# Expert weights loaded in 1 MB transfers of 8 KB per partition instead of 2 MB transfers of 16 KB

**Profiler page.** The page is one execution under the profiler, slowest core; times in us unless marked ns, Lnnn a source line. Parts: engine busy times, 40 slices in busy tenths (PEclk is TensorE's granted clock), DMA queues, the critical chain, the costliest instruction groups (busy, mean ns, idle before and its releaser), DMA issues.

```text
span 1401.1 us, 31043 instructions
## 1 busy us (share of the span) xinstructions
PE 1234.3 (88%) x12281; PEld 593.1 (42%) x12282; DVE 507.6 (36%) x1200; ACT 215.4 (15%) x436; POOL 309.3 (22%) x412
## 2 busy tenths in 40 slices
PE   7989988999879988797889799997988677799887
PEld 6864547975633333242333233432433222233333
DVE  1236865642523333233233233432333322233322
ACT  3135545232100000000000000000000000000000
POOL 3000016300022222222222222322222222132223
PEclk9999999899989999899989999999999988899999
DMA  5221010239689999999999999999999999998991
GB/s 186 66 75 60 31 61 1 62 109 391 239 339 369 416 417 418 418 418 415 417 418 416 416 368 389 414 411 419 418 418 416 416 422 423 419 416 357 419 420 32
DMA packets 63059, 446.08 MB, mean 318 GB/s; under 512 B 12624, under 2 KB 33048, under 8 KB 38448
## 3 DMA queue, kind: packets, MB, share of 16 engines
q1 hardware_dynamic: 46272, 424.58, 73.2%
q0 software_dynamic: 15600, 16.81, 5.6%
q10 hardware_dynamic: 1152, 4.19, 0.7%
HBM read 435.11 MB, written 14.81 MB: 321 GB/s over the span
## 4 chain that ended last, share of the span: by engine, by line
DMA 48%; PE 36%; DVE 6%; issue 5%; ACT 2%; POOL 1%; SPq 1%; POOLq 1%; DVEq 1%; ACTq 0%
DMA BDN<-in_expert_b_down 20%; DMA XG<-hn_scratch,IDXC 18%; PE PS L601 18%; PE PS L952 10%; DMA out<-Y,IDXS 9%; PE PS L965 3%; PE PSC L601 3%; DVE XT L1288 2%; POOL IDXC L368 1%; DVE GU L1297 1%; DMA W<-in_w_in 1%; SPq L199 1%; ACT Y L590 0%; DVEq L1334 0%; PE PS L750 0%
## 5 line engine op out<-in xcount | busy, mean ns | idle before, releaser
L952 PE MATMUL PS<-W,XT 128*32 128x512 f32 x5184 | 601.1, 617 | 124.9 <-DVE XT L1288 116.9
L952 PEld LDWEIGHTS PS<-W,XT 128*32 128x32 f32 x5184 | 167.5, 113 | 518.1 <-issue 398.6
L965 PE MATMUL PS<-W,AT 128*32 128x256 f32 x5184 | 294.6, 379 | 1.2 <-DVE AT L1308 1.2
L601 PE MATMUL PS<-W 128*128 128x512 f32 (+7 forms) x994 | 265.9, 427 | 2.5 <-issue 0.7
L965 PEld LDWEIGHTS PS<-W,AT 128*32 128x32 f32 x5184 | 168.5, 110 | 146.7 <-issue 47.9
L601 PEld LDWEIGHTS PS<-W 128*128 128x128 f32 (+2 forms) x994 | 164.6, 196 | 84.7 <-issue 73.2
L1297 DVE TENSOR_TENSOR GU<-PS,BGU 128x512 f32<-128x512 f32 x81 | 56.0, 692 | 348.5 <-PE PS L952 344.7
L386 POOL DMA_INDIRECT out<-Y,IDXS x81 | 130.0, 1605 | 103.2 <-ACT Y L590 96.4
L590 ACT ACTIVATE Y<-SIG,ident 128x256 f32<-128x256 f32 x81 | 41.2, 508 | 626.8 <-DMA out<-Y,IDXS 603.2
L371 POOL DMA_INDIRECT XG<-hn_scratch,IDXC x82 | 87.8, 1070 | 73.8 <-POOL IDXC L368 67.0
L382 POOL COPY IDXS<-IDX 128x1 uint32 (+1 forms) x81 | 14.8, 183 | 365.0 <-DMA out<-Y,IDXS 364.5
(11 more groups left out here) (245 smaller groups left out, 606.1 us busy)
## 6 DMA issues: line engine op xcount, KB each, us to landing
W<-in_expert_w_gate_up SPq DMA_DIRECT2D x128, 2048.0 KB, 20.5
W<-in_expert_w_down SPq DMA_DIRECT2D x64, 2048.0 KB
W<-in_w_in SPq DMA_DIRECT2D x9, 1024.0 KB, 6.7
W<-in_x SPq DMA_DIRECT2D x8, 512.0 KB, 4.8
W<-in_w_in SPq DMA_DIRECT2D x2, 1040.0 KB, 5.4
W<-in_w_out SPq DMA_DIRECT2D x1, 2048.0 KB, 7.6
W<-in_w_out SPq DMA_DIRECT2D x2, 1024.0 KB, 10.0
out<-W ACTq DMA_DIRECT2D x4, 512.0 KB, 9.9
```

What stands on the lines that cost most here:

```text
L601: return pe.matmul(o, l, r, start=st, stop=sp_)
L952: last = pe.matmul(GPS[32 * j:32 * j + 32, :].rearrange("p (g n) -> p g n", g=2), XT[:, 32 * k:32 * k + 32], rhs, start=(k == 0), stop=(k ...
L965: last = pe.matmul(DPS[32 * j:32 * j + 32, :], AT[:, 32 * k:32 * k + 32], DNW[p][:, k, j * QW:(j + 1) * QW], start=(k == 0), stop=(k == KD ...
```

**Starting point.**

- time, median of three runs: 1400.59 us
- the profiled execution's own time: 1402.91 us
- its span: 1401.1 us
- PE busy: 1234.3 us (88%)
- DVE, POOL, ACT busy: 507.6, 309.3, 215.4 us
- mean granted TensorE clock: 0.947
- weight queue (q1): 46272 packets, 424.58 MB, 73.2% of 16 engines
- indirect transfers (q0): 15600 packets, 16.81 MB, 5.6%
- chain that ended last: DMA 48%, PE 36%, DVE 6%

**Task.**

```python
def clamped_swiglu_expert(xb, w_gu, b_gu, w_down, b_down):
    gu = xb @ w_gu + b_gu                      # w_gu: 1024 x 2048
    gate = jnp.minimum(gu[:, :D_FF], SWIGLU_LIMIT)
    up = jnp.clip(gu[:, D_FF:], -SWIGLU_LIMIT, SWIGLU_LIMIT)
    act = (up + 1.0) * (gate * jax.nn.sigmoid(gate * SWIGLU_ALPHA))
    return act @ w_down + b_down               # w_down: 1024 x 1024

h = h + concat(attention(u), deltanet(u)) @ w_out      # u = rms_norm(h)
h = h + moe_ffn(rms_norm(h), ...)    # top-4 of 32, softmax over the four logits
```

**Patch.** Each 2 MB transfer becomes two of 1 MB, issued one behind the other under the same wait and counting on the same semaphore, whose awaited values double. A partition's contiguous piece falls from 16 KB to 8 KB, for gate/up (one slice instead of two) and for down (two instead of four). Bytes, order and buffers stay.

```diff
                 for q in parts:
                     if through is not None:
                         sp.wait_ge(S_(f"gu_read{q}" if q < 3 else "gu_ps"), through)
-                    sp.dma_start(GUW[p][:, 2 * q:2 * q + 2, :],
-                                 w_gu[e].rearrange("(p k) n -> p k n", p=P)[:, 2 * q:2 * q + 2, :]).then_inc(S_(f"gu_in{p}{q}"), 16)
+                    for k in (2 * q, 2 * q + 1):
+                        sp.dma_start(GUW[p][:, k:k + 1, :],
+                                     w_gu[e].rearrange("(p k) n -> p k n", p=P)[:, k:k + 1, :]).then_inc(S_(f"gu_in{p}{q}"), 16)
...
-                    sp.dma_start(DNW[p][:, 4 * q:4 * q + 4, :],
-                                 w_dn[e].rearrange("(p k) n -> p k n", p=P)[:, 4 * q:4 * q + 4, :]).then_inc(S_(f"dn_in{p}{q}"), 16)
+                    for k in (4 * q, 4 * q + 2):
+                        sp.dma_start(DNW[p][:, k:k + 2, :],
+                                     w_dn[e].rearrange("(p k) n -> p k n", p=P)[:, k:k + 2, :]).then_inc(S_(f"dn_in{p}{q}"), 16)
...
-            for q in range(4):
-                sp.dma_start(GUW[0][:, 2 * q:2 * q + 2, :],
-                             w_gu[0].rearrange("(p k) n -> p k n", p=P)[:, 2 * q:2 * q + 2, :]).then_inc(S_(f"gu_in0{q}"), 16)
+            gu_part(0, 0, range(4))
...
                     if first_of_expert and k % 2 == 0:
-                        pe.wait_ge(S_(f"gu_in{p}{k // 2}"), rnd)
+                        pe.wait_ge(S_(f"gu_in{p}{k // 2}"), 2 * rnd)
...
-                    pe.wait_ge(S_(f"dn_in{p}0"), rnd)
-                    pe.wait_ge(S_(f"dn_in{p}1"), rnd)
+                    pe.wait_ge(S_(f"dn_in{p}0"), 2 * rnd)
+                    pe.wait_ge(S_(f"dn_in{p}1"), 2 * rnd)
```

**Forecast.** The prediction took the kernel from about 400 us on to be bound by the expert weight stream at 417 GB/s. Its sum was 1400.6 - 14 (holes and last gathers) + 8 (more pieces) = 1395 us, range 1378 to 1412.

**Outcome.** The edit cost 0.7% of the run time.

The changed kernel takes 1409.16 us (median of nine runs, 1405.08 to 1414.39) against 1399.7 us (nine runs, 1395.81 to 1402.8). The ratio is 1.007, 95% interval 1.0048 to 1.0092: slower by 9.5 us. The forecast was 1395 us, faster.

The account below looks back on a forecast made before the run.

Parts of the forecast that it names:

- What bounds the kernel: From about 400 us on, a stream of expert weights at 417 GB/s: 402.7 MB need 966 of the stage's 1000 us.
- the doubled issues off the path: Weight queue: issuing twice the transfers costs no time, since the queue holds several transfers.
- the sum: Whole kernel: 1400.6 us, less 14 won back, plus 8 for more pieces, gives 1395 us.
- 5 ns a piece: Weight stream: 24,576 more pieces at an estimated fixed 5 ns each, over 16 engines, cost 8 us.
- the 14 us that shorter scatters and gathers were to win: Expert stage: perhaps 12 us from closed holes in the weight stream and 2 from the last two gathers.
- the 19 us of holes: Weight stream: 4 us at 800 to 830, 5 at 1250 to 1300, an estimated 10 in smaller dips; 12 close.
- a fall of 3.3 us: Scatter beside the stream: halved pieces halve its some 7 us of waiting, from 10.7 to 10.8 us to about 7.4.
- Two us from the last gathers: The last two gathers, shortened by smaller weight pieces, give 2 us more.
- The strongest way to be slower: Weight stream: 8 KB pieces run at about 400 GB/s, 40 us more, kernel 1427 us; full size not expected; slower 0.28.

**Why the prediction was wrong.**

**What bounds the kernel was right.** The expert stage was taken for a stream of weights at the full rate of the DMA engines, with the doubled issues off the path. With twice the transfers but pieces of 16 KB the kernel took 1399.55 us against 1400.44.

The time of 1409 us lies inside the range that was given, 1378 to 1412 us, but it owes that to the width of the range: the sum had the change win 6 us, and it lost 9.5.

**The main cause: smaller pieces slow the stream.** Each contiguous piece of a partition's row costs an engine about 8.5 ns beside its bytes, at 16, 8 and 4 KB alike. Cutting 24,576 pieces in two took the stream from 417 to 412 GB/s at the same DMA share of 1.02, 12.9 us over 402.65 MB. Pieces of 8 KB in the old 2 MB transfers took 1408.2 us, as slow as the change (1409.16), and pieces of 4 KB 1435.27 us at 401 GB/s. The forecast allowed 5 ns a piece, 8 us in all: that term was too small by 5 us. The Trainium skill ("DMA: Bandwidth & Descriptors", "Why small descriptors are slow (HBM only)") names a fixed overhead of about 3 cycles per packet on the engine's bus, and "Where 436 GB/s comes from" gives the fabric 850 MHz. An estimate from the two, with one packet for each piece, is 3.5 ns; the traces show the sign and more than twice the size.

**The step that failed: the 14 us that shorter scatters and gathers were to win.** The forecast took the 19 us of holes in the stream for the work of slow scatters, of which 12 would close, and 2 more for the last two gathers. About 2 us of holes closed, and the end grew by 1.8 us.

The scatters did get shorter. GpSimd's timeline in the changed kernel (start, length, operation, idle time before and its end) shows the copy of the next index, which waits for the scatter:

```profile
859.78 1.61 POOL L386 DMA_INDIRECT out<-Y,IDXS  x1 [1.80 <-ACT Y L590]
...
868.54 0.18 POOL L382 COPY IDXS<-IDX 128x1 uint32 x1 [0.46 <-DMA out<-Y,IDXS]
```

And the same with twice the transfers and the old 16 KB pieces:

```profile
868.23 1.60 POOL L386 DMA_INDIRECT out<-Y,IDXS  x1 [1.19 <-ACT Y L590]
...
879.28 0.18 POOL L382 COPY IDXS<-IDX 128x1 uint32 x1 [6.14 <-DMA out<-Y,IDXS]
```

8.8 us against 11.1, both from issue to the copy that follows the landing; with 2 MB transfers in pieces of 8 KB it was 8.9. It is the size of the pieces and not that of the transfers that a scatter waits behind. The forecast was a fall of 3.3 us, about half of the 7 us that a scatter took longer beside the stream than alone; it was 2.3, a third.

But the pace of the scatters had not made the holes. Two holes in the stream, 361 GB/s from 800 to 830 us and 373 from 1250 to 1300, had been read as waits for buffers that slow scatters held back. The same two windows of the kernel before have PE busy for 29.97 of 30 and for 49.13 of 50 us. PE's own timeline there (start, length, line, operation, idle time before) shows blocks back to back, 10.3 us apart, while the stream is at its lowest (367 and 298 GB/s from 810 to 830 us), and a wait only later:

```profile
812.01 7.04 PE L952 MATMUL PS<-W,XT 128*32 128x512 f32 x64
...
822.33 7.04 PE L952 MATMUL PS<-W,XT 128*32 128x512 f32 x64
...
832.65 7.04 PE L952 MATMUL PS<-W,XT 128*32 128x512 f32 x64
...
856.47 7.07 PE L952 MATMUL PS<-W,XT 128*32 128x512 f32 x64 [2.28 <-DVE XT L1288]
```

Through the second hole, from 1249.10 to 1280.17 us, they are 10.3 to 10.4 us apart. PE itself was full in both holes. In the changed kernel the hole near 1275 us looks so:

```profile
1250.00:1260.00 10.00, 10.00 (x132) 4.27 (x128) 4.56 (x13) 0.93 (x2) 2.58 (x5) 1.00 1.04 411
1260.00:1270.00 10.00, 10.00 (x132) 4.23 (x128) 3.44 (x8) 0.92 (x2) 2.73 (x5) 1.00 1.02 419
1270.00:1280.00 10.00, 10.00 (x128) 4.18 (x124) 3.45 (x8) 0.93 (x2) 2.98 (x4) 1.00 0.58 210
1280.00:1290.00 10.00, 10.00 (x128) 4.18 (x124) 4.47 (x12) 0.90 (x2) 3.17 (x4) 1.00 1.00 379
```

The queue's own timeline in that stretch:

```profile
1261.35 1.21 SPq L201 DMA_DIRECT2D BDN<-in_expert_b_down  x1
1279.24 5.97 SPq L207 DMA_DIRECT2D W<-in_expert_w_gate_up  x8
```

Nothing is issued from 1262.6 to 1279.24 us, since both buffers are in use, and the queue runs dry. PE is busy for 10.00 of 10 us all the while, at its own 10.3 us a block, and no faster scatter shortens that. The missing bytes of 1250 to 1300 are 5.4 us before ((418 - 373) x 50 / 418) and 5.7 after ((412 - 365) x 50 / 412); those of 800 to 900, at 389 and 393 GB/s, are 6.9 and 4.6 us. Some 2 us of holes closed instead of 12. They are a dip that the pace did make: from 850 to 860 us, around the wait of 2.28 us above, the kernel before moved 339 GB/s and the changed one 421. The dips at the stage's start, 385 to 420 and 420 to 500 us, cost 10.7 us before (at 340 and 396 GB/s) and 10.6 after (358 and 381). In the saturated stretches the faster pace was worth nothing: PE came to the end of an expert sooner and waited longer for the next, 271.2 us instead of 202.9.

**Two us from the last gathers** did not reach the end either. From the last wait for a bias on the chain to the end passed 60.0 us before and 61.8 after. The gathers did leave the chain, but PE had stood idle for longer and met its next block at a lower clock. PE's first block behind that wait, before:

```profile
1344.13 7.07 PE L952 MATMUL PS<-W,XT 128*32 128x512 f32 x64 [2.95 <-DVE XT L1288]
```

And in the changed kernel:

```profile
1353.91 9.96 PE L952 MATMUL PS<-W,XT 128*32 128x512 f32 x64 [8.67 <-DVE XT L1288]
```

The window around it (start:end, length, engines' busy us, granted clock, DMA share, GB/s):

```profile
1350.00:1360.00 10.00, 6.09 (x32) 1.50 (x36) 4.51 (x13) 0.93 (x2) 3.18 (x4) 0.51 1.01 423
```

After 8.67 us of idling the granted clock was 0.51, which is about the lower of its two levels, 1.2 GHz; after 2.95 us of idling the kernel before had 1.00, the full 2.4 GHz. The matmuls took 9.96 us instead of 7.07, and these 2.9 us outweigh what the shorter gathers gave.

**The strongest way to be slower**, that smaller pieces cost rate, named the right mechanism and gave it 40 us, from one transfer in 4 KB pieces that moved 362 GB/s when full. The weight stream in 4 KB pieces ran at 401 GB/s. The lone transfer's rate probably held its start and end as well; it said little of a queue that is never empty.

**The sum as it came out:** 12.9 us of slower stream for pieces of 8 KB, against 9.5 us (the change) and 7.8 us (pieces alone) measured; 39.7 us (12.9 + 26.8) for 4 KB against 34.8. So smaller pieces seem to have given back 3 to 5 us each time, of which 2 are seen in the holes; 2 us either way are within what the rates allow. When the changed kernel was made to hold its output tile until blocks came every 12.4 us or so, it took 1415.45 us, 6.3 us more. That points the same way, but it is no measure of the gain: the tile was held so long that a hole of some 7 us opened between 900 and 1000 us, which the kernel before does not have. How much the faster pace was worth, and how much of it came from scatters and how much from gathers, stays open.

**What to carry to other kernels.**

Where a stream keeps the DMA engines full, count the contiguous pieces: each cost an engine some 8.5 ns here, so halving 16 KB pieces cost 1.3% of the stream and quartering them 4%. Transfers could be halved without a cost that could be measured while the pieces stayed whole, as by every second partition. Before a dip in a stream is put down to a slow helper, look at whether the computing engine is full in that same window; and a long total of waits beside a saturated stream can vanish, 603 us down to 58, with at most a few microseconds of it reaching the end.

**What the runs showed of the hardware.**

- A fixed cost of a piece was seen at sizes as large as 8 and 4 KB: 417.5, 412 and 401 GB/s for 16, 8 and 4 KB, in proportion to the number of pieces. The packets took 611, 309 and 159 ns in the median.
- An adding scatter of 128 rows beside the full weight queue took 11.1 us from issue with 16 KB pieces and 8.8 with 8 KB. On the chain, which leaves the issue out, it took 10.7 with 16 KB pieces and 3.83 once the weight queue was empty. Halving the transfers and leaving the pieces did not shorten it.
- SyncE's issues took longer with smaller pieces: that of the small bias transfer 0.561 us in the median and 0.566 at most before, 0.578 and 0.593 with twice the transfers and whole pieces, 0.675 and 2.318 with 2 MB transfers in pieces of 8 KB, 0.977 and 3.097 in the changed kernel. The DMA engines were full in all of them, at a share of 1.02 or 1.03, so nothing points to a cost of its own; no run took it apart.
- The faster pace made PE wait longer at a time. After 8.67 us of idling the granted clock was 0.51 and a block's first matmuls took 9.96 us, after 2.95 us it was 1.00 and they took 7.07.
